# The second expert table read as two whole passes, with weight matrices built on the chip, in place of one gather per expert

### Which function is being tuned?

```python
N_KEYS = 128; N_EXPERTS = N_KEYS * N_KEYS; PEER_HEADS = 8; PEER_TOPK = 16; PEER_CHUNK = 128
def chunk_fn(hc):                        # 128 tokens of 1024
    q = (hc @ wq).reshape(PEER_CHUNK, PEER_HEADS, 2, D_HALF)
    s = jnp.einsum('chsd,hskd->chsk', q, subkeys)
    vals, idx = lax.top_k(s, PEER_TOPK)
    cand = vals[:, :, 0, :, None] + vals[:, :, 1, None, :]
    cand_idx = idx[:, :, 0, :, None] * N_KEYS + idx[:, :, 1, None, :]
    sc, pos = lax.top_k(cand.reshape(PEER_CHUNK, PEER_HEADS, PEER_TOPK * PEER_TOPK), PEER_TOPK)
    ex = jnp.take_along_axis(cand_idx.reshape(PEER_CHUNK, PEER_HEADS, PEER_TOPK * PEER_TOPK), pos, axis=-1)
    g = jax.nn.softmax(sc, axis=-1)
    act = jax.nn.gelu(jnp.einsum('chkd,cd->chk', u[ex], hc), approximate=False)
    return jnp.einsum('chk,chkd->cd', g * act, v[ex])
# ... behind it: x + gt2 * rmsnorm(result)
```

### What does the change do?

Expert (i, j) is row 128 i + j of the second table. For each tile a weight matrix of 128 x 128 x 128 (first key, second key, token) is built in SBUF: VectorE writes, for a group of four tokens, a matrix of slots by first keys that holds the weights; ScalarE writes slots by second keys as ones and zeros (a square, then a ReLU of one minus it); TensorE multiplies the two, and ScalarE moves the result out of PSUM. The second table is read whole, twice, as 128 loads of 128 rows by SyncE's queue; each load serves two tiles with four matmuls. Tiles 0 and 1 are built beside the dots of tiles 1 and 2, and the first pass runs beside dots 290 to 444, each load held back by a count of dots. Tile 2 is built beside the last dots; tile 3 and the second pass follow them. The four `Fori` loops over tiles are unrolled. The residual is parked in DRAM and read back; scores of tiles 2 and 3 too. The ring of first-table rows has 7 buffers, that of second-table rows 4.

```diff
-RING = 8
+U_RING = 7
+V_RING = 4
...
+    weights_of = [arena[:, a:a + KEYS * P].rearrange("p (j t) -> p j t", t=P) for a in (W_FIRST, W_LATER)]
...
+    GROUP = 4
+    NGROUPS = P // GROUP
+    second_v = peer_v[0].rearrange("(i j) d -> j i d", j=KEYS)
+    PO = [[psum[2], psum[3]], [psum[6], psum[7]]]
+    BUILD = [psum[0], psum[1]]
+    TURN = psum[4]
...
+    BESIDE = {(1, h, j): [(0, 4 * h + n)] for h in range(HEADS) for n, j in enumerate((6, 9, 12, 15) if h == 0 else (3, 7, 11, 15))}
+    for h, js, at in ((0, range(4, NSL), 0), (1, range(NSL), 12), (2, range(4), 28)):
+        BESIDE.update({(2, h, j): [(1, at + n)] for n, j in enumerate(js)})
+    for h, js, at in ((5, range(4, NSL), 0), (6, range(NSL), 12), (7, range(4), 28)):
+        BESIDE.update({(3, h, j): [(2, at + n)] for n, j in enumerate(js)})
+    KEYS_AT = {(1, 0, 3): 0, (2, 0, 3): 1, (3, 5, 3): 2}
+    FINISH_AT = {(3, 4, 4): 0, (3, 4, 10): 1}
...
     def sync6(sp):
+        def stream(k):
+            for j in range(KEYS):
+                n = KEYS * k + j
+                if n >= V_RING:
+                    sp.wait_ge(expert_rows_used, n + 1 - V_RING)
...
+                if k == 0:
+                    sp.wait_ge(dots, NSL * HEADS * 2 + 34 + 6 * j // 5)
...
+                sp.dma_start(v_slot[n % V_RING], second_v[j]).then_inc(v_rows[n % V_RING], 16)
...
     def pool6(pool):
...
-                gather(1, NT * HEADS - 1, HEADS - 1, j, False)
+        for g in range(NG):
+            pool.wait_ge(experts_chosen, g + 1)
             for j in range(NSL):
+                n = NSL * g + j
+                if n >= U_RING:
+                    pool.wait_ge(dots, n + 1 - U_RING)
+                pool.indirect_dma_start(u_slot[n % U_RING], None, peer_u[0],
...
     def scalar6(act):
...
-        def diags(g, hp):
...
+        def second_keys(t, q):
...
+            for c in range(GROUP):
+                tok = GROUP * q + c
+                i = nc.scalar.activation(hot2[:, n % 2, c], key_row, ACT.Square, bias=minus_key2[:, tok:tok + 1])
+            i.then_inc(second_keys_squared, 1)
+            act.wait_ge(second_keys_squared, n + 1)
+            nc.scalar.activation(hot2[:, n % 2], hot2[:, n % 2], ACT.Relu, bias=1.0, scale=-1.0).then_inc(second_keys_hot, 1)
+        def move_weights(t, q):
...
+            act.wait_ge(weights_built, n + 1)
...
+            nc.scalar.activation(weights_of[t % 2][:, :, GROUP * q:GROUP * q + GROUP].rearrange("p j c -> p c j"),
+                                 v3(BUILD[n % 2][:, :]), ACT.Identity).then_inc(weights_moved, 1)
...
+        t = NT - 1
+        second_keys(t, 0)
+        for q in range(NGROUPS):
+            if q + 1 < NGROUPS:
+                second_keys(t, q + 1)
+            move_weights(t, q)
+        for t in (NT - 2, NT - 1):
+            finish(t)
...
     def vector6(dve):
...
+        def first_keys(t, q):
...
+            for c in range(GROUP):
+                tok = GROUP * q + c
+                i = nc.vector.tensor_scalar(hot1[:, n % 2, c], key_row, key1[:, tok:tok + 1], weightT[:, tok:tok + 1],
+                                            ALU.is_equal, ALU.mult)
+            i.then_inc(first_keys_hot, 1)
...
+                if j == 1 and g:
+                    weigh(g - 1)
...
+                nc.vector.tensor_tensor_reduce(u_slot[n % U_RING], u_slot[n % U_RING], h2_row(t), 1.0, 0.0, ALU.mult, ALU.add,
+                                               acts[:, h % 2, j:j + 1]).then_inc(dots, 1)
+                if (t, h, j) in FINISH_AT:
+                    finish(FINISH_AT[t, h, j])
+                beside(t, h, j)
...
     def tensor6(pe):
-        def experts(g, hp, first):
...
+        def build_weights(t):
...
+                for c in range(GROUP):
+                    m = nc.tensor.matmul(BUILD[n % 2][:, P * c:P * c + P], hot1[:, n % 2, c], hot2[:, n % 2, c], start=True, stop=True)
+                m.then_inc(weights_built, 1)
+        def expert_rows(k):
...
+            for j in range(KEYS):
+                n = KEYS * k + j
+                pe.wait_ge(v_rows[n % V_RING], 16 * (n // V_RING) + 16)
+                for t in range(2):
+                    for h in range(2):
+                        m = nc.tensor.matmul(PO[t][h][:, :], weights_of[t][:, j], v_slot[n % V_RING][:, 512 * h:512 * h + 512],
+                                             start=j == 0, stop=j == KEYS - 1)
+                m.then_inc(expert_rows_used, 1)
```

More of the change, by code:

```diff
@@ L210, in _layer @@
     g1row, sh2row, a2row, g2row = (rows[:, i, :] for i in range(4))
-    cut = Cut(KEEP_END + 8192)
+    cut = Cut(KEEP_END)
+    SC = cut(NT, 2 * HEADS, KEYS)
+    brow = arena[:, KEEP_END:KEEP_END + 7 * D]
+    normed5 = arena[:, KEEP_END:KEEP_END + D]
+    qT = arena[:, KEEP_END + 2048:KEEP_END + 3072].rearrange("p (s n) -> p s n", n=T)
     H2N = cut(NT, D)
-    SC = arena[:, KEEP_END:KEEP_END + (NT + 1) * 2048].rearrange("p (t h k) -> p t h k", h=2 * HEADS, k=KEYS)
-    brow = arena[:, KEEP_END:KEEP_END + 7 * D]
@@ L225, in _layer @@
+    wo = cut(KT, D)
+    wqA = cut(8, KT, P)
+    W_END = cut.at
+    assert W_FIRST == W_LATER + KEYS * P and W_END == W_FIRST + KEYS * P
     square_dump5 = cut(D)
     stats5 = cut(96)
+    stats5_end = cut.at
     yrw = arena[:, ARENA - 2048:].rearrange("p (a b) -> p a b", b=T)
[L228 to L233, removed]
+    cut = Cut(W_FIRST, W_FIRST + KT * D)
@@ new lines, in _layer @@
+    wq2 = cut(2, KT, P)
+    skT = cut(HS, P)
+    qB = cut(2, 3 * P)
+    h2_late = gate.rearrange("p a b -> p (a b)").rearrange("p (t d) -> p t d", d=D)
+    u_home = [xn[:, i] for i in range(NT)] + [b.rearrange("p a b -> p (a b)")[:, D * i:D * i + D]
+                                              for b in (yconv, bonus) for i in range(2)]
+    u_slot, spare = u_home[:U_RING], u_home[U_RING]
+    ROWS_AT = MOD + 2048 + D
+    v_slot = [arena[:, a:a + D] for a in (ROWS_AT + D, ROWS_AT + 2 * D, ARENA - 2048, ARENA - 1024)]
@@ new lines, in _layer @@
+    weights_of = [arena[:, a:a + KEYS * P].rearrange("p (j t) -> p j t", t=P) for a in (W_FIRST, W_LATER)]
+    hot1 = square_dump5.rearrange("p (g c k) -> p g c k", g=2, k=KEYS)
+    hot2 = spare.rearrange("p (g c k) -> p g c k", g=2, k=KEYS)
+    cut = Cut(KEEP_END - 96 - 3 * 2048 - 16 - 4 - 32 - 4 - (PAIRS + 1) * NPAR - 2 * P)
+    key1 = cut(P)
+    minus_key2 = cut(P)
+    cut = Cut(ROWS_AT, ROWS_AT + D)
+    chosen = cut(2, P)
+    weight = cut(2, P)
+    weightT = cut(P)
+    key_row = cut(KEYS)
@@ L234, in _layer @@
+    chosen_int = cut(P)
+    key1_int = cut(P)
+    cut = Cut(stats5_end, ROWS_AT)
     SCs = cut(2, 2, KEYS)
@@ L256, in _layer, with h2_row @@
     posf = table_bank[:, 32:48]
-    expert_f32 = table_bank[:, 48:64]
     cand_number = table_bank[:, 64:128]
     v16 = [v16a, v16b]
[L260 to L265, removed]
+    def h2_row(t):
+        return H2N[:, t] if t < 2 else h2_late[:, t - 2]
     def v3(a):
@@ L377, in _layer @@
     probabilities = sem("probabilities")
-    u_rows = [sem(f"u_rows{i}") for i in range(RING)]
-    v_rows = [sem(f"v_rows{i}") for i in range(RING)]
+    u_rows = [sem(f"u_rows{i}") for i in range(U_RING)]
+    v_rows = [sem(f"v_rows{i}") for i in range(V_RING)]
     dots = sem("dots")
@@ L382, in _layer @@
     expert_weights = sem("expert_weights")
-    weight_diagonals = sem("weight_diagonals")
-    experts_added = sem("experts_added")
-    h2_current = sem("h2_current")
+    x2_saved = sem("x2_saved")
+    scores_saved = sem("scores_saved")
+    scores_reloaded = [sem(f"scores_reloaded{i}") for i in range(2)]
+    tile_turned = sem("tile_turned")
+    tile_keys = sem("tile_keys")
+    first_keys_hot = sem("first_keys_hot")
+    second_keys_squared = sem("second_keys_squared")
+    second_keys_hot = sem("second_keys_hot")
+    weights_built = sem("weights_built")
+    weights_moved = sem("weights_moved")
+    expert_rows_used = sem("expert_rows_used")
+    x2_loaded = sem("x2_loaded")
     final_scalar = sem("final_scalar")
@@ L1034, in sync5 @@
             sp.dma_start(wq2[:, i % 2], wq_v[:, :, P * i:P * i + P]).then_inc(wq_loaded[i % 2], 16)
+        sp.wait_ge(late_scores_moved, HS)
+        sp.dma_start(score_dram, SC[:, 2:NT].rearrange("p t h k -> p t (h k)")).then_inc(scores_saved, 16)
     def pool5(pool):
@@ L1038, in pool5 @@
         nc.gpsimd.memset(YT, 0.0).then_inc(y_transpose_zeroed, 1)
+        for t in range(NT):
+            pool.wait_ge(norm1_vector, 5 * t + 4)
+            pool.dma_start(x2_dram[t], xn[:, t, :]).then_inc(x2_saved, 16)
     def scalar5(act):
@@ L1246, in tensor5 @@
         columns(NT - 1)
-    PO = [psum[6], psum[7]]
     NSL = TOPK
+    NG = NT * HEADS
+    GROUP = 4
+    NGROUPS = P // GROUP
     out_v = out[0].rearrange("(t p) d -> t p d", p=P)
[L1253 to L1258, removed]
-    def sync6(sp):
[L1261 to L1264, removed]
+    second_v = peer_v[0].rearrange("(i j) d -> j i d", j=KEYS)
@@ new lines, in _layer, with finish, store @@
```

(252 more changed lines are left out.)

53 lines of the change are left out of this document (22 added, 31 removed).

### Where does the old version spend its time?

One profiled execution on the slowest core, in us unless ns is written; L12 is line 12 of the kernel. 1 busy time (PEld: TensorE's weight loads), 2 busy tenths in 40 slices (PEclk: granted clock), 3 DMA queues, 4 the chain that ended last, 5 costly groups with the idle time before them and its releaser, 6 DMA issues.

```text
span 2309.0 us, 25155 instructions
## 1 busy us (share of the span) xinstructions
PE 1864.3 (81%) x6530; PEld 984.0 (43%) x6530; DVE 1451.8 (63%) x3631; ACT 621.2 (27%) x1409; POOL 1229.8 (53%) x1476
## 2 busy tenths in 40 slices
PE   6988797999999798888997677777667777677777
PEld 2544345888988456344442222222222222222223
DVE  1279943777877647666665666675666676576672
ACT  2245401242332332222222222222222222222222
POOL 1100002222222006777777777777777777777774
PEclk9999898999999799999999999999999999999999
DMA  7133343554453619999999999999999999999997
GB/s 228 44 114 108 104 136 99 133 149 124 129 143 80 211 39 327 391 398 394 398 389 368 347 392 401 403 407 374 357 378 381 410 406 378 361 409 400 408 398 275
DMA packets 318280, 657.50 MB, mean 285 GB/s; under 512 B 71776, under 2 KB 172224, under 8 KB 317888
## 3 DMA queue, kind: packets, MB, share of 16 engines
q0 software_dynamic: 150336, 552.67, 61.9%
q1 hardware_dynamic: 167808, 103.36, 15.9%
HBM read 633.40 MB, written 22.54 MB: 284 GB/s over the span
## 4 chain that ended last, share of the span: by engine, by line
PE 36%; DMA 32%; issue 12%; DVE 12%; POOL 4%; ACT 2%; SPq 2%; DVEq 0%; POOLq 0%; ACTq 0%; PEldq 0%
DMA arena<-in_peer_v_dram,arena 25%; PE bank L1568 13%; PE bank L2048 6%; DMA arena<-in_peer_u_dram,arena 4%; POOL arena L1277 3%; PE bank L1580 3%; PE bank L1176 2%; DMA arena<-in_w_mod_dram 1%; PE bank L1229 1%; PE bank L989 1%; PE bank L997 1%; PE bank L2050 1%; DVE arena L1550 1%; PE bank L972 1%; PE bank L856 1%
## 5 line engine op out<-in xcount | busy, mean ns | idle before, releaser
L1568 PE MATMUL bank<-arena 128*128 128x512 f32 x2048 | 994.2, 616 | 316.3 <-DMA arena<-in_peer_v_dram,arena 263.4
L1550 DVE CUSTOM_DVE_ANT_0 arena<-arena 128x1024 f32<-128x1024 f32 x512 | 627.6, 1228 | 421.1 <-DMA arena<-in_peer_u_dram,arena 412.1
L1568 PEld LDWEIGHTS bank<-arena 128*128 128x128 f32 x2048 | 360.8, 192 | 945.2 <-issue 530.4
L1277 POOL DMA_INDIRECT arena<-in_peer_u_dram,arena x512 | 562.1, 1098 | 173.2 <-PE bank L1568 80.7
L1277 POOL DMA_INDIRECT arena<-in_peer_v_dram,arena x512 | 528.5, 1032 | 163.8 <-issue 127.0
L1310 ACT ACTIVATE arena<-arena 128x128 f32<-128x128 f32 x512 | 197.7, 400 | 796.1 <-PE bank L1568 793.8
L2048 PE MATMUL bank<-arena 128*128 128x512 f32 x432 | 208.3, 613 | 10.1 <-PEq L400 6.3
L606 POOL TENSOR_TENSOR arena<-arena 64x256 f32<-64x256 f32 x12 | 7.6, 632 | 232.6 <-DMA arena<-tri_scratch 232.6
L2048 PEld LDWEIGHTS bank<-arena 128*128 128x128 f32 x432 | 84.7, 197 | 84.3 <-issue 74.2
L1580 PE MATMUL bank<-arena 128*128 128x384 f32 x256 | 85.8, 493 | 2.5 <-DMA arena<-in_peer_wq_dram 1.7
L1176 PE MATMUL bank<-arena 128*128 128x512 f32 x128 | 60.0, 628 | 12.2 <-DMA arena<-in_w_out_dram 12.2
(11 more groups left out here) (299 smaller groups left out, 2345.8 us busy)
## 6 DMA issues: line engine op xcount, KB each, us to landing
arena<-in_w_mod_dram SPq DMA_DIRECT2D x24, 1024.0 KB, 6.8
arena<-in_peer_wq_dram SPq DMA_DIRECT2D x32, 512.0 KB, 8.5
arena<-in_w_in_dram SPq DMA_DIRECT2D x27, 512.0 KB, 4.2
arena<-kr_scratch SPq DMA_DIRECT2D x96, 128.0 KB, 3.7
arena<-in_peer_u_dram,arena POOLq DMA_INDIRECT x512, 6.6
arena<-in_peer_v_dram,arena POOLq DMA_INDIRECT x512, 6.6
bk_scratch<-arena POOLq DMA_DIRECT2D x8, 768.0 KB, 3.7
kr_scratch<-arena POOLq DMA_DIRECT2D x8, 768.0 KB, 5.6
```

What stands on the lines that cost most here:

```text
L1277: pool.indirect_dma_start(ring[:, j % RING, :], None, table, bass.IndirectOffsetOnAxis(ap=idx[:, hi % 4, j:j + 1].bitcast(U32), axis=0)).t ...
L1550: nc.vector.tensor_tensor_reduce(u_ring[:, j % RING, :], u_ring[:, j % RING, :], h2cur, 1.0, 0.0, ALU.mult, ALU.add, acts[:, h % 2, j:j + ...
L1568: m = nc.tensor.matmul(PO[h][:, :], diag[:, j % 4], v_ring[:, j % RING, 512 * h:512 * h + 512], start=hp == 0 and j == 0, stop=hp == HEADS ...
```

### What were the times without the change?

| what | value |
|---|---|
| median of 3 runs | 2307.26 us (2293.18 to 2317.74) |
| profiled execution, its own time | 2310.96 us |
| its span in the trace | 2309.0 us |
| busy: PE / PE weight load / DVE / ACT / POOL | 81% / 43% / 63% / 27% / 53% |
| moved by DMA | 657.50 MB, mean 285 GB/s |
| share of the gathers' queue | 552.67 MB, 61.9% of 16 engines' span |
| chain that ended last | PE 36%, DMA 32%, issue 12%, DVE 12% |

### What happened to the run time?

Change in run time: +13.9%.

| | before | after |
|---|---|---|
| median of 10 runs | 2309.02 us (2293.18 to 2328.06) | 2627.72 us (2622.64 to 2633.5) |
| ratio | | 1.1385, 95% interval 1.1352 to 1.1419 |
| span of the profiled execution | 2309.0 us | 2627.7 us |
| moved by DMA | 657.50 MB | 531.66 MB |

What follows compares the result with a forecast made beforehand. Transfers bind before; after, the Vector engine limits where only first-table rows move, and the last pass lies behind the dots. Start 883, dots 1143 and tail 320 sum to 2346 us, range 2260 to 2430.

Steps and rivals of the forecast that it cites:

- the price of a matmul: Second pass behind the last dot: 512 matmuls at 29.49 / 68 = 0.434 us, 222 us, say 225.
- 154 dots run beside the first pass: Dots sharing the transfers with the first pass: 2.2 pieces for each of 128 loads at 1.30 us, 366 us.
- Dots need fewer transfers and run faster: Expert stage: 768 pieces in place of 1024, 1.85 us a dot; all dots with their shared work 1143 us.
- the first 256: Dots 0 to 255, at the start of the expert stage: 474 + 32 = 506 us.
- the next 34: Dots after the first 256, run with tile 1's groups: 97 us.
- the last 68: Last dots of the expert stage, with tile 2's groups and two finishes: 174 us.
- VectorE's wait for GELU goes: In the dots: the GELU wait disappears, given as the reason for taking 1.85 us a dot.
- The build of the last tile's weight matrix: Behind the last dot: turning the tile 5 us, then 32 groups paced by the Scalar engine, 2.5 us each, 80 us.
- The finish: Last step, behind the second pass's matmuls: 10 us.
- the start: Everything ahead of the expert stage's dots: 883 us.
- Overlapped builds and cheaper dots: Faster case: groups overlap almost wholly with dots, a dot needs 1.78 us, end build 70 us; about 2260 us.
- Slow strided loads: Slower case: strided loads of the second table run below the gathers' rate; 2430 us.

### Why was the prediction wrong?

The prediction was 2346 us, between 2260 and 2430; the change took 2627.7. Slower was the right side, at 13.9%, but the range missed by 198 us.

**The main cause of the measured outcome.** A dot is VectorE's operation on 128 gathered rows of the first table; a pass reads the whole second table and multiplies it, on TensorE, with the weight matrices of two tiles of 128 tokens. Behind the last dot the change leaves a whole pass, 441 us during which VectorE, GpSimd and the gathers stand still. Before, the same 2048 records of TensorE ran beside the gathers, and only 39 us lay behind the last dot. With half of the second pass's matmuls left out, and all loads kept, the kernel took 2407.9 us: 220 us less, as half of 441 says. That shows TensorE's work, not the loads, as the length of the pass.

**The step that failed: the price of a matmul.** The prediction had 512 matmuls in the second pass at 29.49 / 68 = 0.434 us, 222 us, say 225. The two numbers are the last stretch of TensorE in the chain before, 29.49 us for 68 pieces. But the 68 are records of the profile, and each 32-bit matmul of this kernel leaves two: before, 512 slots with two matmuls each gave 2048 records. So 0.434 us is the price of a record; a matmul costs 0.862 us (441.5 / 512), and the pass 441 us. The term was half of its size: 216 us of the 282 us between forecast and result. The page of the kernel before showed it: 2048 records in the group beside 1024 matmuls in the program. The Trainium skill, "FP8 and Floating Point Precision", section "TensorE Precision Notes", says that true FP32 makes four passes through the array; by it 512 columns at 2.4 GHz would be an estimate of 4 x 512 / 2.4 = 853 ns. The trace agrees to about 1%, with 862 ns at a granted clock of 1.00.

**The same mistake a second time.** For the stretch in which 154 dots run beside the first pass the prediction took the transfers as the limit: 2.2 pieces of 512 KB for each of 128 loads, 366 us. TensorE needs 441 us for that pass. The 154 dots took less than forecast, 323 us, with the transfers full at 401 GB/s, because TensorE's pace had let only 94 of the 128 loads start by then. The rest of the pass was paid for right behind: VectorE stood for 109.7 us at the first finish (the norm and residual sum of tile 0), which needs the end of the pass. With half of the first pass's matmuls left out the wait vanished, the pass took 363 us at 405 GB/s, and the kernel 2552.4 us, 75 us less. So the sum of the transfers was right, for a TensorE twice as fast. No run put the finish behind a later dot; in the program the build of tile 2 waits for the end of the pass as well, so what that would save is not shown.

**What held, and what held by luck.** Dots need fewer transfers and run faster: 1207 us in place of 1387. The prediction had 1143. The first 290 dots took 605 us against 603, in part by luck: the first 256 came to 498 against 506, the next 34 to 106 against 97. The 154 dots beside the first pass were 43 us shorter than forecast, and the last 68, with the wait of 110 us, took 280 against 174; together these make the 64. One reason given for cheaper dots, that VectorE's wait for GELU goes, did not come about: it was 11.0 us before and 32.4 us after. The build of the last tile's weight matrix and the turning of its weights ahead of it took 89.5 us against 85, again with two misses that offset: the four small ScalarE operations of a group took 1.24 us together and not 1.6, the two larger ones 0.63 and 1.02 us and not near 0.5, and a group came every 2.64 us against 2.5. The finish took 12 us against 10. With the start, 877 in place of 883, the errors are 216 + 64 + 4 + 2 - 6 = 280, within rounding of the 282.

**The strongest ways out of the forecast, as it named them.** Overlapped builds and cheaper dots, 2260 us, did not come about. Slow strided loads, 2430 us, a figure for which it gives no working, were not the cause: with half of the matmuls the same loads ran at 291 GB/s in place of 147. They do run below the rate of the gathers (313 GB/s with three of four matmuls left out, against 388 for the transfers of the kernel before from 1230 to 2270 us), but behind TensorE's 441 us that did not show. The pacing of the first pass, which the change brings, moved nothing: without it the kernel took 2627.4 us.

**Where the expected gain went.** The change saves 256 gathers' worth of transfers. Its price is order: a weight matrix needs all dots of its tile, so with two tiles to a pass no matmul with the second table starts before the first 256 dots are weighed and tile 1 is built (1490 us), and the second half not before the last dot. Before, the same matmuls, 1024 x 0.862 = 882 us by the price above, were spread along 1387 us of dots and gathers, during which the transfers were busy throughout (a share of 1.00 to 1.02); after, 110 us of the first half and the whole of the second are exposed. Even with three of four matmuls left out in both passes the kernel took 2320.6 us (one run) beside 2314.0 for the kernel before (2300.3 to 2322.3): the build of the last tile's weight matrix, about 89 us, and a pass of 208 us, now mostly of loads, still follow the dots and eat the gain.

### What carries over to other kernels?

Before a change gathers work into a pass that must wait for the last of its inputs, price the whole pass on each engine and not on the transfers alone: work that was free beside a transfer costs its full time behind it. Divide a piece of the chain by the instructions of the program, not by the records; hold the count of a group against the loops first. Before pacing a stream, ask what sets its speed: here the consumer did, and taking the pacing away moved nothing.

### What did the runs show of the hardware?

- A 32-bit matmul of 128x512 leaves two records of TensorE, 0.431 us apart at a granted clock of 1.00. The record's own duration, 592 ns, overlaps the next and says neither.
- Where TensorE had little but the builds' small matmuls, it was granted 0.50 to 0.52, that is 1.2 GHz for all or nearly all of the time (1126 to 1490 and 1932 to 2174 us), and a group's eight records took 2.05 us in the chain. In both passes, where it stood idle for 2.3 us in all, it had 1.00.
- ScalarE's move of 128x512 out of PSUM took 1.04 us when each word it wrote lay 512 bytes from the one before (line 1402); moves of the same shape out of PSUM into rows in one piece took 0.60 us in the kernel before.
- VectorE's comparison of 128x128 with two per-partition scalars took 0.37 us, more than the 0.31 us that the nearest row of 16 columns had.
- Loads of the second table with four buffers and little else on the transfers came to 313 GB/s, with the transfer engines 90% busy; beside gathers, the transfers reached 405 GB/s together.
